# Conv chains issued in lockstep by generators, and four state buffers instead of two in a hybrid decoder layer

### What is the reference?

```python
# group A, one token of a sampled sequence (per head, S0 is 128 x 128)
S_new = exp(logf)[:, None] * S0 + k[:, None] * v[None, :]
o     = S_new.T @ q
# group B
u  = ga * sigmoid(gb)
c  = causal_depthwise_conv(u, width=31) + conv_b
cn = (c - mean(c)) * rsqrt(var(c) + EPS) * gn_g + gn_b   # per token, per group of 128 channels
o_b = cn * sigmoid(cn)
h  = h + concat(o_a, o_b) @ w_out
h  = h + (silu(n(h) @ w_gate) * (n(h) @ w_up)) @ w_down
```

### Which lines change?

`gn_chain`, `conv_front`, `conv_mid` and `conv_back` become generators that yield behind each instruction they add. `pump` takes the front of a block, the mid of the block before and the back of the one before that, and steps through the three in turn, one instruction each. In the sample loop the state buffers go from two to four, the bf16 copies and the product buffers from one to two, and the loads move from ScalarE's DMA queue to SyncE's; the stores stay on ScalarE's.

```diff
-        S0b = [R_Qt[:, 0:1024], R_Qt[:, 1024:2048]]
-        Snb = R_Kt[:, 0:512].bitcast(BF)
+        S0b = [R_Qt[:, 0:1024], R_Qt[:, 1024:2048], R_KdT[:, 1024:2048], R_Kt[:, 512:1536]]
+        Snbs = [R_Kt[:, 0:512].bitcast(BF), R_Kt[:, 1536:2048].bitcast(BF)]
...
+        def lockstep(gens):
+            gens = [g_ for g_ in gens if g_ is not None]
+            while gens:
+                for g_ in list(gens):
+                    try:
+                        next(g_)
+                    except StopIteration:
+                        gens.remove(g_)
...
         def gn_chain(cacc, ckey, g, n, col0, tmp, sx):
             cb = tmp[1][:, 0:n].bitcast(BF)[:, 0:n]
             sqb = tmp[2][:, 0:n].bitcast(BF)[:, 0:n]
             P.add("act", lambda e: e.activation(out=cb, in_=cacc, func=AF.Copy), [ckey], ["t1" + sx])
+            yield
             P.add("act", lambda e: e.activation(out=sqb, in_=cacc, func=AF.Square), [ckey], ["t2" + sx])
+            yield
...
-                    gn_chain(ch["cacc"], "t5" + ch["sx"], g, n, col, ch["tmp"], ch["sx"])
-
-                def pump(final=False):
+                    yield from gn_chain(ch["cacc"], "t5" + ch["sx"], g, n, col, ch["tmp"], ch["sx"])
+
+                def pump(front_gen, final=False):
                     i = len(chains) - 1
                     if final:
                         i += 1
+                    gens = [front_gen]
                     for (stage, k) in (("mid", i - 1), ("back", i - 2)):
                         if 0 <= k < len(chains) and stage not in chains[k]["done"]:
                             c_ = chains[k]
                             chains[k]["done"].add(stage)
-                            (conv_mid if stage == "mid" else conv_back)(c_["m"], c_["g"], c_["t0"], c_["n"], c_)
+                            gens.append((conv_mid if stage == "mid" else conv_back)(
+                                c_["m"], c_["g"], c_["t0"], c_["n"], c_))
+                    lockstep(gens)
...
-                            conv_front(wa, ka, wg, kg_, m, g, t0, n, ch)
-                            pump()
+                            pump(conv_front(wa, ka, wg, kg_, m, g, t0, n, ch))
...
+        ALIAS = [["Qt%d" % h for h in range(8)], ["Qt%d" % h for h in range(8)],
+                 ["KdT%d" % h for h in range(8)], ["Kt%d" % h for h in range(8)]]
         for s in range(16):
-            S0 = S0b[s % 2]
-            k0 = "S0_%d" % (s % 2)
+            bi = s % 4
+            S0 = S0b[bi]
+            k0 = "S0_%d" % bi
             S03 = S0.rearrange("p (h v) -> p h v", v=128)
-            P.dma("act", [(S03, sh[s].rearrange("h k v -> k h v"))], writes=[k0] + (["Qt%d" % h for h in range(8)] if s < 2 else []),
+            P.dma("sp", [(S03, sh[s].rearrange("h k v -> k h v"))], writes=[k0] + (ALIAS[bi] if s < 4 else []),
                   key="ld_" + k0)
...
-            t3 = big[0].rearrange("p (h v) -> p h v", v=128)
+            t3 = big[s % 2].rearrange("p (h v) -> p h v", v=128)
+            tk = "big%d" % (s % 2)
...
-            P.add("act", lambda e, S0=S0: e.activation(out=Snb, in_=S0, func=AF.Copy), [k0], ["Snb"] + ["Kt%d" % h for h in range(8)])
+            Snb = Snbs[s % 2]
+            sk = "Snb%d" % (s % 2)
+            P.add("act", lambda e, S0=S0, Snb=Snb: e.activation(out=Snb, in_=S0, func=AF.Copy), [k0],
+                  [sk] + (["Kt%d" % h for h in range(8)] if s < 2 else []))
```

More of the change, by code:

```diff
@@ L356, in mm_feat, with drain @@
             return acc, akey
+        def lockstep(gens):
[6 more added lines that the diff above has]
+                        gens.remove(g_)
+        def drain(gen):
+            if gen is not None:
+                for _ in gen:
+                    pass
         def gn_chain(cacc, ckey, g, n, col0, tmp, sx):
@@ L556, in mixer_pass @@
                         if use_tail:
-                            conv_front(wa, ka, wg, kg_, m, g, 0, 30, {}, tail=True)
+                            drain(conv_front(wa, ka, wg, kg_, m, g, 0, 30, {}, tail=True))
                         for (t0, n) in cblocks:
@@ L588, in mixer_pass @@
                                 op=ALU.mult), [tka, "scm"], ["big0" if okey == "ctail" else "big1"])
-                pump(final=True)
-                pump(final=True)
+                pump(None, final=True)
                 for k_ in range(len(chains)):
@@ L595, in mixer_pass @@
                             c_ = chains[k_]
-                            (conv_mid if stage == "mid" else conv_back)(c_["m"], c_["g"], c_["t0"], c_["n"], c_)
+                            drain((conv_mid if stage == "mid" else conv_back)(c_["m"], c_["g"], c_["t0"], c_["n"], c_))
                 if is_main and has_samples:
@@ L695, in f_chain @@
                     yield
[L697 to L704, removed]
             for gp in range(4):
@@ L832, in build_nc @@
             P.add("pe", vbf, ["KdT0", "RV"], ["PA0", "PA1"])
-            t3 = big[0].rearrange("p (h v) -> p h v", v=128)
+            t3 = big[s % 2].rearrange("p (h v) -> p h v", v=128)
+            tk = "big%d" % (s % 2)
             P.add("dve", lambda e, s=s, t3=t3: e.tensor_tensor(
                 out=t3, in0=PA3, in1=kgS[:, :, s:s + 1].to_broadcast([128, 8, 128]), op=ALU.mult),
-                ["PA0", "PA1", "kgS"], ["big0"])
+                ["PA0", "PA1", "kgS"], [tk])
             P.add("dve", lambda e, s=s, S03=S03: e.tensor_tensor(
@@ L840, in build_nc @@
             P.add("dve", lambda e, S03=S03, t3=t3: e.tensor_tensor(out=S03, in0=S03, in1=t3, op=ALU.add),
-                  [k0, "big0"], [k0])
-            P.add("act", lambda e, S0=S0: e.activation(out=Snb, in_=S0, func=AF.Copy), [k0], ["Snb"] + ["Kt%d" % h for h in range(8)])
+                  [k0, tk], [k0])
+            Snb = Snbs[s % 2]
+            sk = "Snb%d" % (s % 2)
+            P.add("act", lambda e, S0=S0, Snb=Snb: e.activation(out=Snb, in_=S0, func=AF.Copy), [k0],
+                  [sk] + (["Kt%d" % h for h in range(8)] if s < 2 else []))
             Snb3 = Snb.rearrange("p (h v) -> p h v", v=128)
@@ L850, in osf @@
                 return ins
-            P.add("pe", osf, ["Snb"] + ["Qb%d" % h for h in range(8)], ["PB0", "PB1"])
+            P.add("pe", osf, [sk] + ["Qb%d" % h for h in range(8)], ["PB0", "PB1"])
             P.dma("act", [(shn_d[s].rearrange("h k v -> k h v"), S03)], reads=[k0], key="st_" + k0)
```

### Where does the old version spend its time?

How to read it: one execution, slowest core, us unless ns; L and a number is a source line. 1 busy time by engine, 2 the same in 40 slices (tenths; PEclk the granted TensorE clock), 3 DMA queues, 4 the chain that set the end, 5 groups by cost and what they waited for, 6 DMA issues and landing times.

```text
span 2707.3 us, 34945 instructions; the slowest of 8 cores (2670.6 to 2707.3 us)
## 1 busy us (share of the span) xinstructions
PE 1953.4 (72%) x13832; PEld 1153.0 (43%) x13832; DVE 755.0 (28%) x1008; ACT 595.3 (22%) x1115; POOL 145.0 (5%) x124
## 2 busy tenths in 40 slices
PE   4667687953466669731128869999999995999970
PEld 2535343442233334520004424444444444888860
DVE  4553553256322222364402311111111110000012
ACT  4353244353232334521101100000000000000110
POOL 1000000100000001000000001001001000000000
PEclk9778698975688789855569989999999997999985
DMA  9946443971122259204494356656655738686644
GB/s 164 126 80 79 122 63 47 146 88 63 39 32 32 32 66 125 32 10 115 124 147 125 111 64 74 83 63 70 84 66 67 80 42 119 99 122 111 112 147 157
DMA packets 338113, 238.67 MB, mean 88 GB/s; under 512 B 5786, under 2 KB 330778, under 8 KB 331552
## 3 DMA queue, kind: packets, MB, share of 16 engines
q0 software_dynamic: 276352, 144.71, 44.8%
q1 hardware_dynamic: 18848, 66.43, 7.5%
q10 hardware_dynamic: 42752, 25.30, 3.3%
HBM read 346.46 MB, written 36.56 MB: 141 GB/s over the span
## 4 chain that ended last, share of the span: by engine, by line
PE 59%; DMA 14%; DVE 12%; issue 7%; ACT 7%; DVEq 0%; another core or an unknown queue 0%; ACTq 0%; SPq 0%; POOL 0%; POOLq 0%
PE PB L352 14%; PE PC L352 14%; PE PA L352 5%; DMA arena<-hscr 3%; PE PB L953 3%; DMA arena<-sh 3%; PE PC L953 3%; PE PA L953 2%; PE PB L508 2%; PE PA L508 2%; DMA arena<-h2scr 2%; PE PC L880 2%; DMA arena<-w_out 2%; PE PA L880 2%; PE PB L722 1%
## 5 line engine op out<-in xcount | busy, mean ns | idle before, releaser
L352 PE MATMUL PB<-arena 128*128 128x512 bf16 (+2 forms) x2160 | 432.6, 357 | 25.1 <-DMA arena<-w_gate 15.7
L352 PE MATMUL PC<-arena 128*128 128x512 bf16 (+2 forms) x2240 | 421.1, 343 | 5.0 <-ACT arena L634 5.0
L352 PEld LDWEIGHTS PB<-arena 128*128 128x128 bf16 x2160 | 190.5, 98 | 243.3 <-issue 35.1
L352 PEld LDWEIGHTS PC<-arena 128*128 128x128 bf16 x2240 | 191.8, 98 | 223.7 <-issue 8.1
L352 PE MATMUL PA<-arena 128*128 128x16 bf16 (+2 forms) x2384 | 202.1, 230 | 9.8 <-ACT arena L634 5.8
L352 PEld LDWEIGHTS PA<-arena 128*128 128x128 bf16 x2384 | 115.5, 97 | 101.6 <-issue 25.4
L953 PE MATMUL PB<-arena 128*128 128x256 bf16 x1056 | 119.4, 275 | 31.1 <-DMA arena<-w_down 31.1
L337 PE MATMUL PT<-arena 128*128 128x128 bf16 (+1 forms) x432 | 40.8, 270 | 129.1 <-DVE arena L331 129.1
L99 POOL DMA_DIRECT2D arena<-w_in x64 | 73.4, 1147 | 1024.0 <-PE PC L571 372.4
L953 PEld LDWEIGHTS PB<-arena 128*128 128x128 bf16 x1056 | 104.1, 99 | 44.7 <-issue 31.8
L962 ACT ACTIVATE arena<-arena 128x256 bf16<-128x256 f32 (+1 forms) x72 | 30.0, 416 | 414.0 <-DVE arena L959 414.0
(11 more groups left out here) (193 smaller groups left out, 2125.8 us busy)
## 6 DMA issues: line engine op xcount, KB each, us to landing
arena<-w_in POOLq DMA_DIRECT2D x64, 1024.0 KB, 10.9
arena<-xall SPq DMA_DIRECT2D x24, 1024.0 KB, 7.6
arena<-w_gate POOLq DMA_DIRECT2D x22, 1024.0 KB, 13.6
arena<-w_up POOLq DMA_DIRECT2D x22, 1024.0 KB, 18.8
arena<-w_down POOLq DMA_DIRECT2D x8, 2816.0 KB, 28.4
arena<-sh ACTq DMA_DIRECT2D x16, 512.0 KB, 5.1
shn<-arena ACTq DMA_DIRECT2D x16, 512.0 KB, 3.5
arena<-w_out POOLq DMA_DIRECT2D x4, 2048.0 KB, 38.2
```

Source lines behind the costliest of these rows:

```text
L352: ins = e.matmul(acc[:, 0:n], wbuf[:, k, m * 128:(m + 1) * 128], rhsT[:, k, t0:t0 + n], start=(k == 0), stop=(k == K - 1))
```

### How fast was the old version?

| | us |
|---|---|
| median of 3 runs | 2701.67 (2698.32 to 2705.03) |
| profiled execution, its own time | 2708.8 |
| span of the slowest core (5) in that execution | 2707.3 |
| spans of all cores | 2670.6 to 2707.3 |
| TensorE busy | 1953.4 (72%) |
| VectorE busy | 755.0 (28%) |
| ScalarE busy | 595.3 (22%) |

### Faster or slower?

Run time went down by 3.7%.

| | us |
|---|---|
| before, median | 2704.49 (10 runs) |
| changed, median | 2602.38 (2600.57 to 2604.91, 8 runs) |
| ratio | 0.9629, 95% interval 0.9618 to 0.9640 |
| changed, profiled execution | span 2603.4, cores 2572.7 to 2603.4 |

In some runs the cores of one die, or of both, ran at a lower granted clock and took longer; ratios and the times of the experiments leave these out (one run of the kernel with two edited names, two of the four with the sample loop alone, which gives no ratio), and without its three such runs the median of before is 2701.75 us. The kernel became 102.1 us faster by the medians of the table (2704.49 - 2602.38), 99.4 us against 2701.75: more than three times the 30.5 us that were forecast.

What follows compares the result with a forecast made beforehand. The state load was taken to bound each sample-loop turn, TensorE's path the first main pass. From 2701.67 us, 26.5 us for the loop and 4 us for the conv part were subtracted, giving 2671 us, range 2658 to 2690.

Steps and rivals of the forecast that it cites:

- The step that failed: Conv part: generators change the order little; the bf16 copy L361 moves ahead of the eviction of the next block's convolution.
- The term put at nothing: Pass with samples: the 16-column blocks have short copies, so no gain was counted.
- The sample loop: Loop over 16 sampled sequences: a turn falls from 8.55 to 6.78 us, 15 turns save 26.5 us.
- the load leaves the chain: Sample loop: with four buffers and loads on SyncE's queue, the state load no longer bounds each turn of 8.55 us.
- a ring through TensorE's program order: Sample loop: product, decay, add, copy, output matmuls, next turn's broadcast matmuls, product again; 4.12 + 2.66 = 6.78 us a turn.
- the second product and bf16 buffers add little: Sample loop: little gain from these buffers, as TensorE's order still ties one turn to the next; no size given.
- The first main pass: TensorE's 1.56 us wait for the bf16 copy becomes one for the square, about 0.5 us less; eight blocks give 4 us.
- The way to slower: Sample loop: overlapping loads and stores delay each other, turn some 9.4 us, costing 13 us, near 2711 us; slower 0.04.
- Not the clock: Experiments' rival C, last main pass: the 61 us come from granted clock rising 0.79 to 0.87; no chance given.

### Why was the prediction wrong in its sum and right in two of its terms?

**The main cause.** About 61 of the 100 us (102.1 by the medians, 99.7 in the traces) come from one kind of wait that fell away in the last main pass, the one with the 16 sample columns. Before, seven of its eight convolutions over 512 columns waited some 11.7 us each for the product of the 16 sample columns; now they wait 2.9 us, for their diagonal matrices. The first of the eight waits as long as before. The wait was put in by name: both products write under the same name `u%d`, and the convolution was recorded behind both. The generators record it between the 16-column block's sigmoid and its product, and the bookkeeping then finds the 512-column product as the last writer. With that recording order undone and every engine's instructions in the same order as in the changed kernel, the waits came back at 11.5 us and the kernel took 2668.55 us in place of 2602.38. With a name of its own for the 16-column product, and nothing else changed in the kernel before, the stretch between the first and the last sample convolution of that pass shrank from 247.5 to 186.7 us, as it does under the whole change (186.5), and the kernel took 2650.07 us in place of some 2704.

**The step that failed.** The prediction said that the conv generators change the order little, and that it counted nothing in the pass with samples because the 16-column blocks have short copies. The order on each engine indeed matters little there: of the 61 us about 3 are left when the wait is put back. The term put at nothing was worth 61 us. The error was to judge a reordered recording by the instruction order alone. In this kernel the recording order sets two things, each engine's program order and the waits between engines, and only the first was looked at.

**What the trace had shown.** The trace of the kernel before had it in plain sight: TensorE idle for 96.7 us, eight times, ahead of the convolution and released by the product at L485. In one of the seven later groups the diagonal matrices were ready at 735.16 us (730.88 + 4.28) and the convolution started at 744.30; 9.1 us, seven times, is an estimate of 64 us, close to the 61 that came. Its timeline names the released instruction, the 512-column convolution, and the releaser, a product of 128x16 that writes columns which this convolution doesn't read. Asking of that releaser "does this one need it?" would have shown a wait without a purpose, and asking "is it still recorded ahead of it?" would have shown that the change removes it.

**The sample loop: right in its mechanism, 31.1 us for 26.5.** The step said that the load leaves the chain and that a ring through TensorE's program order sets 6.78 us for a turn. The ring is there, at 6.51 us. The 0.27 us of difference are mis-sized steps: the first product to the decay takes 1.14 us from start to start, not 1.33 (a figure that was read off the next step, from the decay to the add), and the add to the next product 4.05 us, not 4.12. That the second product and bf16 buffers add little was right too: with the loads moved to SyncE's queue alone, two state buffers and single ones elsewhere, the loop fell from 128.7 to 99.4 us, against 97.6 with everything. The buffers were not what kept the load from running ahead; its issue was, standing in ScalarE's program behind the copy and the store, which wait for the add. The Trainium skill, in "DMA: Bandwidth & Descriptors", section "Issuing engines are not separate DMA queues", says that starting DMAs on several engines saves only the time that the sequencer needs to initiate them, usually small beside the DMA itself. Here the move saved 29 us over 15 turns, about 2 us a turn, where the issue itself took 0.55 us; the measurement decides, and the rest is the wait of the engine that the issue stood behind.

**The first main pass: right in its mechanism, 4.1 us for 4.** The copy now runs under the convolution and the wait for the square takes its place. A block's period fell from 16.86 to 16.34 us, 0.52 for the 0.5 that were counted. That the sum fits so well is in part luck: the 0.5 stood on no row, one of the seven periods lost nothing, and one, of 17.71 us, lost 1.36; why that one was longer isn't shown.

**The way to slower.** That loads and stores hold each other up until a turn takes 9.4 us, a figure that stood on no row, did not occur: on core 5 the state loads landed in 3.8 us (median) where it had been 5.1, and the stores in 3.2 us where it had been 3.5.

**Not the clock.** The granted TensorE clock of the convolution stretch rose from 0.79 to 0.87 of full speed, and over the whole span from about 0.85 to 0.86. With the wait put back it was 0.79 again, and with the wait alone taken away from the kernel before 0.88. TensorE's busy time in the stretch was 148 us before and 150 us after, so the higher clock is no source of the 60 us that the stretch lost; it goes along with the shorter idle time. It isn't shown what the clock gave in other stretches; the convolutions of the last main pass, the sample loop and what came before them make up 97.1 of the 99.7 us that the traces show up to the last matmuls.

### What carries over to other kernels?

Where waits are derived from names in the order of recording, a change that only reorders the recording can add, drop or turn round waits while each engine's program stays the same: list the waits of the long idle gaps and ask of each whether the waiting instruction reads what the releaser writes. Give disjoint parts of a buffer names of their own; here two edited names took 61 us out of one stretch. A load for the next turn has to be issued from an engine whose program isn't held up by this turn; deeper buffers alone leave the issue where it stands in the program (this follows from the program's order; no run here had deeper buffers with the loads left in place).

### What did the runs show of the hardware that was not expected?

In a turn of the sample loop, three VectorE instructions over 128x1024 f32 took 1.22 to 1.23 us each by the profile. The second, which does not depend on the first, started 1.14 us behind it (L866 to L869), before the row of the first ends; the third, which depends on the second, started 1.32 us behind it (L869 to L872). Whether the dependence or the operands make the difference isn't shown: the first product reads PSUM, the other two don't.

The state loads, issued on SyncE's queue, landed in 3.6 to 4.2 us (median of each of the eight cores); issued right behind a store on ScalarE's queue they had taken 4.9 to 5.4 us. With the sample loop alone in the kernel before they took 3.8 to 4.4 us, on SyncE's queue too. Whether the queue or the store issued just before made the difference isn't shown.
